# A hybrid decoder layer on eight cores: norm and gates five units later, statistics of the input ordered differently, and a b_x copy with a strided read and a contiguous write

### Which function is being tuned?

```python
def _layer(h, p, buf_a, buf_b, h0, ...):
    u = _rmsnorm(h, g_norm)
    z = u @ w_in                                # 1024 -> 5 * 1024
    a_val, a_glu, a_gate, b_x, b_gate = split(z)
    v = a_val * sigmoid(a_glu)
    v, new_a = _causal_dwconv(v, buf_a, w_dw_a, b_dw_a)            # 31 taps
    v = silu(_layernorm(v, ln_g, ln_b)) * silu(a_gate)
    xb, new_b = _causal_dwconv(b_x, buf_b, w_conv_b, b_conv_b)     # 4 taps
    yb, h_last = _rglru(xb, h0, w_r, b_r, w_i, b_i, lam)
    yb = yb * silu(b_gate)
    h = h + concatenate([v, yb]) @ w_out
    return h + (p @ w_pe) * sigmoid(h @ w_pg), ...

def _rglru(x, h0, ...):
    r, i = sigmoid(heads(x, w_r) + b_r), sigmoid(heads(x, w_i) + b_i)
    log_a = -8 * r * softplus(-lam)
    a = exp(log_a)
    bx = sqrt(-expm1(2 * log_a)) * (i * x)
    # h[t] = a[t] * h[t-1] + bx[t]
```

### What was edited?

The norm starts at unit 27 and the gates at unit 29 in place of 22 and 24, the value/GLU products and the convolution are spread over 22 and 25 units in place of 17 and 20, and five rounds (units 32 to 36) hold norm and gates alone. The decay root is the Sqrt function in every unit, where late units took Ln and Exp; the exponential comes before the last two SiLUs of a unit's gates, and those two move to the next unit. In the head, ScalarE squares all 8 chunks of a tile, GpSimd adds four of them and VectorE the others, TensorE sums three tiles where it summed two, and half of a tile's products goes ahead of the next tile's `xstat`. Taps get four buffers instead of three, and some loads are issued in another order. `bx_copy` reads its bank with a stride and writes contiguously. The diff, without the declarations of semaphores and the list of weight pieces (which goes on to unit 36):

```diff
@@ -22,7 +22,7 @@
 NU = 32
 RING = 8
 NBANK = 7
-NT_T = 3
+NT_T = 4
 NHB = 20
 KB1 = 1024
 
@@ -33,14 +33,15 @@
 
 A_AT = [[] for _ in range(NU)]
 for _k in range(8, 32):
-    A_AT[1 + (_k - 8) * 17 // 24].append(divmod(_k, 4))
+    A_AT[1 + (_k - 8) * 22 // 24].append(divmod(_k, 4))
 A_FIRST = [(c, nt) for nt in range(NT) for c in range(2)]
 A_NO = {a: n for n, a in enumerate(A_FIRST + [a for l in A_AT for a in l])}
 CONV_AT = [[] for _ in range(NU)]
 for _i in range(NU):
-    CONV_AT[1 + 20 * _i // 32].append(_i)
-U_ST = 21
-U_CEN, U_LN, U_GT = 22, 23, 24
+    CONV_AT[1 + 25 * _i // 32].append(_i)
+U_ST = 26
+U_CEN, U_LN, U_GT = 27, 28, 29
+NV = U_GT + 8
 
 
 def weight_pieces():
...
@@ -394,9 +396,12 @@
                         pe.wait_ge(a_sqx, kc + 1)
                         i = pe.matmul(ps[:], lhsT=ones32[:], rhs=xsq[0][kc][:], start=(kc == 0), stop=(kc == 7))
                 else:
-                    pe.wait_ge(p_xadd, 4 * t)
-                    for j in range(2):
-                        i = pe.matmul(ps[:], lhsT=ones32[:], rhs=xsq[t % 2][4 * j][:], start=(j == 0), stop=(j == 1))
+                    q = xsq[t % 2]
+                    pe.wait_ge(p_xadd, 3 * t)
+                    pe.matmul(ps[:], lhsT=ones32[:], rhs=q[0][:], start=True, stop=False)
+                    pe.wait_ge(v_xadd, 2 * t)
+                    pe.matmul(ps[:], lhsT=ones32[:], rhs=q[4][:], start=False, stop=False)
+                    i = pe.matmul(ps[:], lhsT=ones32[:], rhs=q[6][:], start=False, stop=True)
                 i.then_inc(e_xs, 1)
 
...
@@ -573,13 +578,10 @@
 
             xstat(0)
             xstat_s()
-            a_unit(0, 0)
-            xstat(1)
-            a_unit(1, 0)
-            for t in range(1, NT):
+            for t in range(NT):
+                a_unit(0, t)
                 if t < NT - 1:
                     xstat(t + 1)
-                a_unit(0, t)
                 a_unit(1, t)
             bx(0)
             for u in range(NU):
@@ -603,8 +605,10 @@
                 if u >= U_GT:
                     gate(4 * (u - U_GT) + 2)
                     gate(4 * (u - U_GT) + 3)
-                if u == U_CEN + 7:
-                    held.clear()
+            for u in range(NU, NV):
+                for n in range(4 * (u - U_GT), 4 * (u - U_GT) + 4):
+                    gate(n)
+            held.clear()
             for s in range(NT):
                 for m in range(8):
...
@@ -642,6 +646,8 @@
 
             def root_x(t):
                 ps = bank_of[("x", t)]
+                if t >= 2:
+                    act.activation(out=rbs[:, 0:1], in_=ones32[:, 0:1], func=AF.Ln)
                 act.wait_ge(e_xs, t + 1)
                 act.activation(out=ps[:], in_=ps[:], func=AF.Ln, scale=1.0 / D, bias=EPS).then_inc(a_lnx, 1)
...
@@ -663,7 +669,8 @@
                                    func=AF.Copy).then_inc(a_stB, 1)
                 if u >= 3:
                     act.wait_ge(e_cb, u - 2)
-                act.activation(out=nat(bxt[:, 3 + nt * TN:3 + (nt + 1) * TN]), in_=rq(ps[:]), func=AF.Copy).then_inc(a_bx, 1)
+                act.activation(out=bxt[:, 3 + nt * TN:3 + (nt + 1) * TN].rearrange("p (q r) -> p q r", r=4),
+                               in_=ps[:].rearrange("p (r q) -> p q r", r=4), func=AF.Copy).then_inc(a_bx, 1)
 
             def tanh_glu(c, nt):
...
@@ -688,10 +695,6 @@
                 act.wait_ge(e_i, u + 1)
                 ps_i = bank_of[("i", u)]
                 act.activation(out=ps_i[:], in_=ps_i[:], func=AF.Tanh, scale=0.5, bias=dcol(D_HBI, c)).then_inc(a_thi, 1)
-
-            def gate_exp(u):
-                c = u // 4
-                ps = bank_of[("r", u)]
                 act.wait_ge(a_thr, u + 1)
                 if u >= 2:
                     act.wait_ge(v_hb, u - 1)
@@ -706,12 +709,6 @@
             def gate_sqrt(u):
                 act.wait_ge(p_a2, u + 1)
                 act.activation(out=a2[u % 2][:], in_=a2[u % 2][:], func=AF.Sqrt, scale=-1.0, bias=1.0).then_inc(a_a2, 1)
-
-            def gate_root(u):
-                act.wait_ge(p_a2, u + 1)
-                act.activation(out=a2[u % 2][:], in_=a2[u % 2][:], func=AF.Ln, scale=-1.0, bias=1.0).then_inc(a_lnr, 1)
-                act.wait_ge(a_lnr, u - U_CEN + 1)
-                act.activation(out=a2[u % 2][:], in_=a2[u % 2][:], func=AF.Exp, scale=0.5).then_inc(a_a2, 1)
 
             def silu_gate(n):
                 c, nt = divmod(n, 4)
@@ -784,18 +781,20 @@
             act.wait_ge(v_dec, 3)
             bx_copy(0)
             for u in range(NU):
-                late = u >= U_LN
                 if u < NU - 1:
                     bx_copy(u + 1)
-                if 2 <= u <= U_CEN and u % 2 == 0:
+                if u >= 2 and u % 2 == 0:
                     gate_sqrt(u - 2)
                     gate_sqrt(u - 1)
                 if u == U_ST:
                     act.wait_ge(e_st, 1)
                     act.activation(out=mean2[:], in_=bank_of[("mean",)][:], func=AF.Square).then_inc(a_msq, 1)
-                if U_LN <= u < U_LN + 8:
-                    silu_ln(4 * (u - U_LN))
-                    silu_ln(4 * (u - U_LN) + 1)
+                if u > U_GT:
+                    silu_gate(4 * (u - U_GT) - 2)
+                    silu_gate(4 * (u - U_GT) - 1)
+                if u >= U_LN:
+                    for n in range(4 * (u - U_LN), 4 * (u - U_LN) + 4):
+                        silu_ln(n)
                 if u >= U_GT:
                     silu_gate(4 * (u - U_GT))
@@ -803,25 +802,23 @@
                     tanh_glu(c, nt)
                 for i_ in CONV_AT[u]:
                     conv_out(i_)
-                gate_tanh(u)
-                if not late:
-                    gate_exp(u)
-                if U_LN <= u < U_LN + 8:
-                    silu_ln(4 * (u - U_LN) + 2)
-                    silu_ln(4 * (u - U_LN) + 3)
+                gate_exp(u)
                 tanh_bg(u)
-                if u >= U_GT:
-                    silu_gate(4 * (u - U_GT) + 2)
-                    silu_gate(4 * (u - U_GT) + 3)
-                if late:
-                    gate_exp(u)
-                    gate_root(u - 1)
                 if u == U_ST:
                     act.wait_ge(v_var, 1)
                     act.activation(out=rstd[:], in_=rstd[:], func=AF.Ln, bias=EPS).then_inc(a_lnv, 1)
                     act.wait_ge(a_lnv, 1)
                     act.activation(out=rstd[:], in_=rstd[:], func=AF.Exp, scale=-0.5).then_inc(a_rstd, 1)
-            gate_root(NU - 1)
+            gate_sqrt(NU - 2)
+            gate_sqrt(NU - 1)
+            for u in range(NU, NV):
+                if u == NU:
+                    silu_gate(4 * (u - U_GT) - 2)
+                    silu_gate(4 * (u - U_GT) - 1)
+                for k in range(4):
+                    if u < U_LN + 8:
+                        silu_ln(4 * (u - U_LN) + k)
+                    silu_gate(4 * (u - U_GT) + k)
             for s in range(NT):
                 for m in range(8):
...
@@ -881,17 +878,16 @@
 
         @block.vector
         def _(dve):
-            def uT_scale(t):
+            def uT_scale(t, kcs):
                 dve.wait_ge(a_rbx, t + 1)
-                for kc in range(8):
+                for kc in kcs:
                     dve.scalar_tensor_tensor(out=uT[:, kc, t * TN:(t + 1) * TN], in0=xf[t][:, kc, :], scalar=vcol(V_GN, kc),
                                              in1=bank_of[("x", t)][:], op0=ALU.mult, op1=ALU.mult).then_inc(v_uT, 1)
 
-            def add_sq(t):
-                for j in range(2):
-                    dve.wait_ge(a_sqx, 7 * t + 1 + 2 * j + 2)
-                    dve.tensor_tensor(out=xsq[t % 2][2 * j][:], in0=xsq[t % 2][2 * j][:], in1=xsq[t % 2][2 * j + 1][:],
-                                      op=ALU.add).then_inc(v_xadd, 1)
+            def add_sq(t, j):
+                q = xsq[t % 2]
+                dve.wait_ge(a_sqx, 8 * t + j + 2)
+                dve.tensor_tensor(out=q[j][:], in0=q[j][:], in1=q[j + 1][:], op=ALU.add).then_inc(v_xadd, 1)
 
             def uT_scale_s():
                 dve.wait_ge(d_xs, 16)
@@ -1017,46 +1013,58 @@
             dve.tensor_scalar(out=der[:, D_S1, :], in0=der[:, D_T3, :], scalar1=-4.0, scalar2=None, op0=ALU.mult).then_inc(v_dec, 1)
             dve.wait_ge(a_smp, A_S["sqx"])
             dve.tensor_reduce(out=xsum[:], in_=over_c(xsqs), axis=mybir.AxisListType.X, op=ALU.add).then_inc(v_smp, 1)
-            uT_scale(0)
+            uT_scale(0, range(8))
             uT_scale_s()
-            add_sq(1)
+            add_sq(1, 4)
+            add_sq(1, 6)
             for t in range(NT):
-                if t < NT - 1:
-                    uT_scale(t + 1)
                 if t < NT - 2:
-                    add_sq(t + 2)
+                    uT_scale(t + 1, range(6))
+                    add_sq(t + 2, 4)
+                    uT_scale(t + 1, range(6, 8))
+                    add_sq(t + 2, 6)
+                elif t < NT - 1:
+                    uT_scale(t + 1, range(8))
```

(91 more changed lines are left out.)

### What did one profiled run look like?

The page is one execution under the profiler, slowest core; times in us unless marked ns, Lnnn a source line. Parts: engine busy times, 40 slices in busy tenths (PEclk is TensorE's granted clock), DMA queues, the critical chain, the costliest instruction groups (busy, mean ns, idle before and its releaser), DMA issues.

```text
span 724.2 us, 10917 instructions; the slowest of 8 cores (712.1 to 724.2 us)
## 1 busy us (share of the span) xinstructions
PE 636.1 (88%) x3184; PEld 284.1 (39%) x3184; DVE 435.5 (60%) x640; ACT 403.6 (56%) x602; POOL 185.8 (26%) x231
## 2 busy tenths in 40 slices
PE   5677999999999799999777788778999999999892
PEld 2122344444444344444333333333444444455340
DVE  0555246657676456669896666665738457636374
ACT  3453355856765555869878677776415244423252
POOL 1445111321311322223377444431630000000000
PEclk9778999999999899999978899999999999989996
DMA  8934505436453625355248544355391151550203
GB/s 228 290 65 68 88 15 93 76 57 110 67 93 54 95 37 101 53 99 83 36 75 148 102 73 73 59 87 114 90 279 60 43 175 16 128 189 1 91 30 120
DMA packets 42217, 68.18 MB, mean 94 GB/s; under 512 B 6992, under 2 KB 20688, under 8 KB 41376
## 3 DMA queue, kind: packets, MB, share of 16 engines
q0 software_dynamic: 19616, 28.88, 25.6%
q1 hardware_dynamic: 22544, 38.59, 18.2%
HBM read 79.15 MB, written 10.83 MB: 124 GB/s over the span
## 4 chain that ended last, share of the span: by engine, by line
PE 60%; DVE 13%; ACT 9%; issue 8%; DMA 6%; POOL 1%; DVEq 1%; SPq 1%; ACTq 0%; POOLq 0%
PE psg L415 26%; PE psg L449 8%; PE psg L510 6%; PE psg L476 4%; PE psg L500 4%; PE psg L498 4%; PE psg L439 3%; DVE xb L959 3%; DVE xb L954 2%; DMA ring<-w_in 2%; DMA sca_sb<-scaT 2%; ACT L698 2%; PE psg L514 1%; PE psg L399 1%; DMA xf<-xT_p 1%
## 5 line engine op out<-in xcount | busy, mean ns | idle before, releaser
L415 PE MATMUL psg<-uT,ring 128*128 128x512 bf16 x1024 | 252.8, 399 | 23.4 <-ACT aa L698 16.9
L415 PEld LDWEIGHTS psg<-uT,ring 128*128 128x128 bf16 x1024 | 101.9, 101 | 154.4 <-issue 49.4
L1204 POOL TENSOR_TENSOR asq<-aa 128x512 f32<-128x512 f32 x32 | 33.2, 1037 | 236.5 <-ACT aa L698 236.4
L449 PE MATMUL psg<-vI,T 128*128 128x512 bf16 x288 | 67.7, 386 | 4.0 <-DMA T<-taps 3.7
L476 PE MATMUL psg<-uT,ring 128*128 128x512 bf16 x256 | 61.6, 391 | 8.5 <-DVE cvb L976 6.1
L500 PE MATMUL psg<-mixB,cvb 128*128 128x512 bf16 x256 | 63.5, 393 | 0.0
L1210 POOL TENSOR_TENSOR cv<-cv,accQ 128x512 f32<-128x512 f32 x32 | 43.2, 1370 | 53.5 <-DVE cv L969 53.5
L666 ACT ACTIVATE bxt<-psg 128x512 bf16<-128x512 f32 x32 | 42.5, 1329 | 18.7 <-PE psg L415 18.7
L905 DVE TENSOR_SCALAR xb<-psg,cst_sb 128x512 f32<-128x512 f32 x32 | 24.0, 750 | 47.1 <-PE psg L439 47.1
L737 ACT ACTIVATE mixB<-hb 128x512 bf16<-128x512 f32 x24 | 15.1, 629 | 63.5 <-DVE hb L982 63.5
L673 ACT ACTIVATE th<-psg 128x512 f32<-128x512 f32 x32 | 18.9, 597 | 53.6 <-PE psg L415 53.5
(11 more groups left out here) (207 smaller groups left out, 1043.4 us busy)
## 6 DMA issues: line engine op xcount, KB each, us to landing
ring<-w_in POOLq DMA_DIRECT2D x40, 256.0 KB, 6.7
T<-taps POOLq DMA_DIRECT2D x32, 288.0 KB, 5.6
hb<-xT_p SPq DMA_DIRECT2D x32, 256.0 KB, 4.7
yT_p<-hb SPq DMA_DIRECT2D x32, 256.0 KB, 2.3
xf<-xT_p SPq DMA_DIRECT2D x6, 1024.0 KB, 21.8
vI<-vch SPq DMA_DIRECT2D x32, 128.0 KB, 2.6
cvb<-cvb SPq DMA_DIRECT2D x32, 128.0 KB, 3.5
cvb<-w_out POOLq DMA_DIRECT2D x12, 256.0 KB, 4.7
```

The lines of the kernel that those rows point to most:

```text
L415: i = pe.matmul(ps[:], lhsT=w[:, kc * 128:(kc + 1) * 128], rhs=uT[:, kc, nt * TN:(nt + 1) * TN], start=(kc == 0), stop=(kc == 7))
L449: i = pe.matmul(ps[:], lhsT=T[i_ % NT_T][:, dq, :], rhs=vI[:, g, dq:dq + TN], start=(dq == 0), stop=(dq == 8))
L1204: pool.tensor_tensor(out=a2[u % 2][:], in0=aa[u % 2][:], in1=aa[u % 2][:], op=ALU.mult).then_inc(p_a2, 1)
```

### What were the times without the change?

| | before |
|---|---|
| median of 3 runs | 724.63 us |
| the profiled execution's own time | 725.69 us |
| span of the profiled core (of all cores) | 724.2 us (712.1 to 724.2) |
| its mean granted TensorE clock | 0.931 |
| TensorE matmul busy | 636.1 us (88%) x3184 |
| VectorE busy | 435.5 us (60%) x640 |
| ScalarE busy | 403.6 us (56%) x602 |
| GpSimd busy | 185.8 us (26%) x231 |
| wait of TensorE in `xstat` for GpSimd's sums | 9.8 us, 2 times |
| wait of TensorE for the exponentials (`aa`) | 16.9 us, 6 times |
| `spread_v`, issue to landing | 2.6 us |

### What did the forecast say?

TensorE was taken to bound the loop until normalisation, then the VectorE and ScalarE chain in crowded units. 724.6 - 13 (norm and gates) - 6 (head) + 3 (stall) - 1 (copy) = 708 us, range 697 to 721.

### Faster or slower?

The edit saved 3.9% of the run time.

The changed kernel takes 696.76 us (median of 4 runs, 696.41 to 696.99) where the kernel before, measured beside it, took 725.29 us. The ratio is 0.9608, with a 95% interval of 0.9586 to 0.963: 28.5 us faster, past the low end of the forecast range.

A forecast was written before the change was run, and what follows sets the result against it.

The forecast's parts named there:

- The stage of norm and gates: Late units with norm and gates: spreading convolution work and running five rounds of gates alone was to save 13 us.
- 35 - 18 - 4: Stage of norm and gates: loss in six units before, minus loss in three after, minus draining; 13 us gained.
- the 35: Units with norm, gates and recurrence before the change: six, each losing 5.9 us of TensorE time, about 35 us.
- the one that was read: Late unit whose chain step through VectorE and ScalarE returned after 17.6 us, against 11.7 us of matmul work.
- the 18: Units with recurrence, norm and gates together after the change: three, still losing 5.9 us each, 18 us.
- the 4: Rounds of gates alone: perhaps 4 us lost to draining the last recurrences.
- The rounds of gates alone run at TensorE's pace: Five rounds after the units: 32 matmuls, 6.9 us each, with ScalarE's SiLUs at most 6.5 us.
- The other side of the bet: Rounds of gates alone at 11 us each (+20 us) and no head gain: 732 us; slower given 0.11.
- The head: Start of kernel: half a tile's work before the next statistic and a shorter GpSimd chain gain 6 us.
- The stall in unit 22: Unit 22, now shared by the last value tile and the first convolution needing it: about 3 us lost.
- The b_x copy: Copy on ScalarE falls from 1329 ns towards 0.81 us; on the path only in late units, 1 us gained.

### Why was the prediction wrong?

The forecast was 708 us with a range of 697 to 721, and the kernel takes 696.8: 28.5 us faster, not 17. The direction and the main cause were right. The sizes of the terms were not, and two things that change the time, the order within a unit and a stall in the kernel before, had no term.

The main cause of the result is the schedule: the a_gate products, which had shared eight units with the recurrence, now share three with it, and the rest runs in five rounds with no recurrence in them. Putting back this schedule alone took the changed kernel from 696.8 to 708.4 us. In the stage from the first gate to the first product with w_out it is worth 16.4 to 18.6 us, of 23.2 that the stage gained.

- **The stage of norm and gates: 13 us forecast, 23.2 measured. This is the step that failed.** It was "35 - 18 - 4": six crowded units (norm, gates and recurrence together) that lose 5.9 us each before, three after, and 4 us for draining the recurrences. The term that was most off is the 35. Before the change those six units took 108.7 us in the trace (373.76 to 482.44 us) for 324 matmuls, 70.1 us at 0.216 us each, so they lost 38.6: the first took 19.9 us, where the one that was read took 17.6. The last two gate units, counted as free, lost another 4.4. After the change the three units lose 16.6 us (47.3 for 142 matmuls) and the rounds 3.2 (37.8 for 160). The loss fell from 43.0 to 19.8, and of the 10.2 us that the forecast missed here 8.0 lie in the 35, 1.4 in the 18 and 0.8 in the 4.
- **The order within a unit had no term.** The exponential now comes ahead of two SiLUs, and TensorE no longer waits for the bank that it frees (16.9 + 2.4 us of such waits before, none after). With this order put back alone the kernel took 703.8 us, so it is worth 7.0. The sum held that a crowded unit would go on losing 5.9 us; with the old order the three of them take 54.6 us for the same 142 matmuls and lose about 24. That the 18 us came out close to the 16.6 measured is luck: two errors met, a loss per unit read too small and an order that took part of it away. The reordering stands in the diff, and the forecast priced only the schedule. The exponential also sits behind a change of ScalarE's function table, 1.28 us each time. The Trainium skill, "ScalarE activation tables: per-element evaluation and per-set limits", section "What a function is on this engine", puts functions of different sets one table load of 1283 ns apart; the trace agrees with 1283 ns per load. Each of the 2.8 us waits before was a last SiLU, this load and the exponential one behind the other.
- **The rounds of gates alone run at TensorE's pace: right.** 6.9 us of matmuls were foreseen for each and 37.8 us were measured for five, with 19.82 us busy of 20. The other side of the bet, 11 us a round because of return transfers and GpSimd, didn't come.
- **The head: 6 us forecast, 1.5 measured.** The wait for the sums of squares did go (9.8 us to none). But TensorE now waits 10.0 us for the u tile that VectorE scales, where it was 2.2. VectorE hands over a piece of 742 ns at a time, and the first value product of a tile now runs as the pieces come. In the second and the third token tile one of these waits is 1.8 and 2.4 us long, for a piece that comes behind an addition of 1.6 us, one of those of the squares that VectorE makes. The third matmul of each statistic adds 0.86 us, three times. That the wait would change its name and mostly stay was missed.
- **The stall in unit 22: 3 us forecast, 5 to 6 measured.** The wait itself was 3.8 us, and the unit takes 18.2 us for 12.1 us of matmuls. Moving the last value tile one unit forward took the kernel to 691.0 us, 5.8 less; in the traces 4.5 to 5.5 us of that stand in the units up to the statistics. What the stall costs beyond the wait is the lower clock behind it: the matmuls that follow take 0.63 us in the records in place of 0.38.
- **The units up to the statistics were to cost 3 us, the stall, and gave 3.6.** The kernel before had a hole of its own that the forecast overlooked in the list of waits: one wait of 3.7 us for taps in unit 12, which took 18.9 us for 12.1 us of work. Its length differs by core, and the cores with the longest were the slowest: the three cores with 3.7 us or more of it have spans of 723.6 to 724.2 us, the four with at most 1.7 us spans of 712.1 to 716.1. Either of two parts of the change takes it away. With the late schedule and three tap buffers, 695.8 and 696.5 us, no core waits for taps; with the early schedule and four buffers none does either. With the early schedule and three buffers all eight wait again, the longest wait from 0.5 to 2.8 us, and unit 12 takes 12.7 to 16.7 us, against 12.8 to 19.0 before. Yet that kernel takes 708.0 us, as with four buffers, so what the hole was worth in time isn't shown. Nor is why it is somewhat shorter there than before; the new order of the loads on GpSimd may be the reason.
- **The b_x copy: 1 us forecast, 2.7 measured.** The copy fell from 1.33 to 0.60 us, lower than the 0.81 that was assumed. With the copy put back alone the kernel took 699.5 us. Up to unit 21 the units keep their lengths to a tenth of a microsecond, so what it gives comes later, where ScalarE and VectorE set the pace; a part of it lies inside the 23.2 us of the stage of norm and gates.

The single reversals (11.6 for the schedule, 7.0 for the order, 2.7 for the copy, 0 for the buffers) add up to 21.3 of the 28.5 us. The 11.6 is net of the stall in unit 22, which the early schedule doesn't have. About 7 us are left. The hole in unit 12, 6.8 us on the slowest core, is in none of the four, since none of them alone brings it back. The head (1.5 us) and unit 0 (8.3 us before on the slowest core, 6.7 after) are in none either. No run took these three apart.

### What carries over to other kernels?

When one engine is full and two others are in a chain only while several kinds of work share a unit, spread the kinds apart: let the units that have the recurrence carry dense products with few followers, and run products with long tails where nothing else competes. Then look inside the unit for the instruction that frees a bank, and put it ahead of everything on its engine that nobody waits for, above all ahead of an instruction that itself waits for the full engine. Price every gap in the full engine from its unit's whole length and not from the wait alone, and look for it on the slowest cores, since it may not stand on the others.

### What did the runs show of the hardware?

- A copy of 128x512 from a bank to bf16 takes 1.33 us on ScalarE when it reads contiguously and writes every fourth element (8 bytes apart), and 0.60 us when it reads 512 bytes apart and writes contiguously. That is no more than a tanh of the same shape from bank to f32 (0.60 us), so the strided read of the bank costs nothing here.
- A wait of 3.8 us in TensorE's row of full-clock matmuls made its unit 6.0 us longer than its matmuls. In the 20 us around it the mean granted clock was 0.91, between its two levels of 1.2 and 2.4 GHz, where it had been 1.00 for the 240 us before.
- In the kernel before, a wait for taps in unit 12 had another length on each core, which shows how the price grows. For 12.1 us of matmuls the unit took 12.8 to 13.0 us with a wait of 0.6 or 0.7 us, 14.0 with 1.7, 16.6 with 2.7 and 18.8 to 19.0 with 3.7 or 4.1. So the waits of 2.7 us and more lost 1.8 to 3.1 us on top of themselves, the shorter ones 0.3 at most.
